# Eight of the sixteen 1/rms products of a layer move to GpSimd, and four plain up-projection pairs stand where five stood

## The chip, the cores and the metric

The kernel runs on all 8 cores of one Trainium2 chip. The metric is the device time in microseconds of the slowest core. The cores exchange nothing; each works on its own rows.

## What is computed

Two layers of a decoder trunk, for prompt rows and for sampled rows with their old states. The part that matters here is the second half of a layer, the gated ConvFFN:

```
x  = x + mix @ w_out                        # (T, 2048)
h2 = rmsnorm(x, norm2_g)                    # x * r * g, r = 1/rms of the row
up = h2 @ w_up                              # (T, 11264): two sides of 5632
up_c, new_ffn = causal_dwconv(st_ffn, up, ffn_conv_w)    # width 3 along the rows
act = silu(up_c[..., :5632]) * up_c[..., 5632:]
x  = x + act @ w_down
```

## The kernel before

Each core holds its rows transposed: features on the 128 partitions, T = 1200 rows (W = 1170 used here) along the free dimension. `hB` is x times the gain in bf16, 16 chunks of 128 features, without the 1/rms factor; `R0` is that factor, float32, one value for each row, repeated on all partitions.

The up-projection goes through 44 pairs f of 128 feature columns, side 0 and side 1, of 22 pairs in each of two parts. The first `NPLAIN` pairs are plain: `proj` multiplies raw `hB` with the weights (48 matmuls of 390 rows into one of two PSUM tiles, banks 0 to 2 and 3 to 5 in turn), and VectorE multiplies by `R0` while it takes the result out of PSUM (the eviction, line 1432). All later pairs go by Strassen's scheme: seven products P1 to P7 of half the size (112 matmuls of 293 rows for both sides together) in place of eight. These need quarters of the true h2, with 1/rms in them, and differences of the quarters. `normalised` (line 1172) makes them on VectorE as a list of steps: 16 products of `hB` and `R0` (line 1182; quarters B11, T1, B21, B22, four products each, 128 x 1172 elements) and 8 differences of 128 x 2344 elements (line 1187; T3, T1, T2, T4). The steps are dealt out among the work of the plain pairs by `some(n)`: two ahead of the first, one behind each eviction, two or one behind each convolution, and all that is left behind the first convolution of the last plain pair, where `weight_sums` follows with four sums of the first Strassen unit's weights (lines 1200 to 1209).

The order of work on an engine is the order in which it is written; waits on semaphores tie the engines together. PE's first Strassen product waits for the last difference:

```
                if part == 0:
                    pe.wait_ge(*dve_done.at("T", l))
                first_product(l, part, units[0])
                middle_products(l, part, units[0])
```

Strassen's products use PSUM by pairs of banks: pair k is banks 2k and 2k + 1. `pairs_of` gives each unit its three pairs, (0, 1, 2) or (3, 2, 1) in turn, in such a way that the last unit of a part leaves the tiles free that the down-projection takes. `claim` makes PE wait for whoever still has to read the banks.

The convolution of one side is ScalarE's first tap (line 958) and four SCALAR_TENSOR_TENSOR on VectorE (line 1149); `gated` multiplies the two sides (line 1244). GpSimd only issues the weight loads, in the order in which PE uses them, into a ring of ten halves (line 559): a load waits until PE has left its place.

Of the kernel before, what the change touches and what calls it, by code (L numbers as in the profile page):

```python
# [10 lines left out]
MUL, ADD, SUB = ALU.mult, ALU.add, ALU.subtract  # L11
# [8 lines left out]
HC = 586  # L20
# [1 line left out]
NCORES = 8  # L22
NHALF = 10
NF = 44
NPLAIN = 5
UPS = [(0, 22), (22, 44)]
DOWNS = [[(0, 22), (22, 22)], [(0, 22), (22, 18)]]
F_ROW, NF_ROW = 40, 4
# [2 lines left out]
T = NP + NS  # L31
KEEP = 30
W = T - KEEP
LO_GLU, LO_SHORT, LO_POOL = (0, 30), (27, 30), (15, 30)
LO = 30
FIRST = 32
# [104 lines left out]
def _emit(nc, book):  # L141
# [254 lines left out]
    def strassen(part):  # L396

        return [f for f in range(*UPS[part]) if f >= NPLAIN]

    def pairs_of(part, f):  # L400

        odd = (f - strassen(part)[0] + 1 - part) % 2
        return (3, 2, 1) if odd else (0, 1, 2)

    def state_rows(n):
# [141 lines left out]

    @block.gpsimd
    def _(pool):
        for n, (key, src, nk, _freed) in enumerate(loads):  # L550
            kind, l, i = key[:3]
            if 1 < n < 5:
                pool.wait_ge(*x_in[5 * n - 5].at("start"))
            if kind == "G" and i == 0 and l > 0:
                pool.wait_ge(*pe_done.at("Q", l - 1, 0))
            half, before = place[key]
            for ended in before:
                pool.wait_ge(*pe_done.at(*ended))
            pool.dma_start(out=wr[:, half * 8:half * 8 + nk, :], in_=src).then_inc(*w_in[half].hit(*key))  # L559
            if kind == "A" and i == 1:  # L560
                pool.dma_start(out=poolw[:], in_=pool_w_d[l].rearrange("g c d -> c g d")).then_inc(*pw_in.hit(l))
            if key[:3] == ("D", LAST, 1) and key[3] in row_after:
                if key[3] == row_after[0]:
                    for dc in range(12, 16):
                        pool.wait_ge(*x_out[dc].at("D", LAST, 0))
                k = row_after.index(key[3])
                r = (F_ROW + k) * 128
                pool.dma_start(out=wrow[:, k, :], in_=w_down_d[LAST, r:r + 128, :]).then_inc(*wrow_in.hit(k))
# [568 lines left out]
    def _(v):  # L1137
# [34 lines left out]

        def normalised(l):

            quarters = ((B11, 0, 0), (T1, 0, W - HC), (B21, 8, 0), (B22, 8, W - HC))
            for q, (dst, k0, c0) in enumerate(quarters):
                for k in range(0, 8, 2):
                    if q == 0 and k == 0:
                        for dc in range(16):
                            v.wait_ge(*x_out[dc].at("O", l))  # L1180
                    r = R0[:, LO + c0:LO + c0 + HC].unsqueeze(1).to_broadcast([128, 2, HC])
                    v.tensor_tensor(out=dst[:, k:k + 2, :], in0=hB[:, k0 + k:k0 + k + 2, c0:c0 + HC], in1=r, op=MUL).then_inc(*dve_done.hit("q", l, q, k))  # L1182
                    yield
# [69 lines left out]
        for l in range(DEPTH):  # L1253
# [159 lines left out]
            v.wait_ge(*fvec_in.at(l))  # L1413
            v.wait_ge(*act_done.at("R", "S", 2 * l + 1))
            if l == 0:
                v.tensor_tensor(out=R0[:, LO:FIRST], in0=R0[:, LO:FIRST], in1=first2, op=MUL).then_inc(*dve_done.hit())
            else:
                v.memset(R0[:, LO:FIRST], 0.0).then_inc(*dve_done.hit())
            v.wait_ge(*dve_done.last())
            steps = normalised(l)  # L1420

            def some(n):
                for _ in range(n):
                    next(steps, None)

            some(2)
            for f in range(NPLAIN):
                for side in range(2):
                    key = ("U", l, f, side)
                    free_rows(l, f, side)  # L1430
                    v.wait_ge(*pe_done.at(*key))
                    v.tensor_tensor(out=by3(E[side][:, 0:W]), in0=spread(tile_of[key], W), in1=by3(R0[:, LO:T]), op=MUL).then_inc(*dve_done.hit("ev", *key))  # L1432
                    some(1)
                    ffn_conv(l, f, side)
                    if f == NPLAIN - 1 and side == 0:
                        some(24)
                        weight_sums(l, NPLAIN)
                    some(2 - side)
                gated(l, f)
            for part, (lo, hi) in enumerate(UPS):  # L1440
                units = strassen(part)
# [116 lines left out]
```

## Time and profile before

| | us |
|---|---|
| median of 3 timed runs | 3051.08 |
| lowest and highest | 3045.64, 3052.74 |
| the profiled execution's own time | 3045.52 |
| its span, first to last instruction, slowest core | 3044.0 |
| spans of the 8 cores | 3012.4 to 3044.0 |
| TensorE busy | 2894.3 (95%) |
| VectorE busy | 1753.7 (58%) |
| ScalarE busy | 917.7 (30%) |
| GpSimd busy | 497.5 (16%) |

The profile is one execution, and its rows are those of the slowest core, core 3. PE is TensorE, DVE VectorE, ACT ScalarE, POOL GpSimd, SP the sync engine's queue. Busy shares are averages over very different stages. In layer 0 the plain pairs run from 504 to 591 us, in layer 1 from 1966 to 2052 us.

### The profile page before, as it was taken

To read this page: it belongs to the slowest core of one execution; us is meant where nothing else is said; L and a number is where in the kernel's file an instruction comes from. 1 tells how busy PE (TensorE), PEld (TensorE's weight loads), DVE (VectorE), ACT (ScalarE), POOL (GpSimd) and SP (SyncE) were. 2 spreads that over 40 slices of the span, in tenths; PEclk is the share of its full clock that TensorE was granted. 3 is DMA by queue.
4 is the path that set the end of the run, shared out by engine and by line. 5 is a ranking of instruction groups with operands and counts; after the bars stand their busy time and mean duration, and the time that the engine had idled before them with its cause. 6 is when DMAs were issued, how large, how long until landed. Compare 5 with 4: busy or idle time off the path is not lost.

```text
span 3044.0 us, 53056 instructions; the slowest of 8 cores (3012.4 to 3044.0 us)
## 1 busy us (share of the span) xinstructions
PE 2894.3 (95%) x20174; PEld 1889.0 (62%) x20174; DVE 1753.7 (58%) x1949; ACT 917.7 (30%) x1486; POOL 497.5 (16%) x506
## 2 busy tenths in 40 slices
PE   3999989899999999999999998999998999999598
PEld 1555555577755677765555555557775567777355
DVE  3886424988821488862268752298883128887013
ACT  5212123245500245442221212224551004454003
POOL 1111111122211222211111111112221122221010
PEclk9999999999999999999999999999999999999799
DMA  9876899587799987879997689967878998886983
GB/s 190 126 91 70 140 186 119 60 81 74 98 136 166 138 78 77 83 100 164 173 156 106 71 112 198 136 64 71 77 76 136 173 144 84 79 77 67 195 90 126
DMA packets 806293, 348.89 MB, mean 115 GB/s; under 512 B 755636, under 2 KB 773420, under 8 KB 804652
## 3 DMA queue, kind: packets, MB, share of 16 engines
q0 software_dynamic: 746848, 191.14, 71.7%
q1 hardware_dynamic: 49872, 145.68, 15.9%
q10 hardware_dynamic: 9324, 8.68, 1.3%
q8 instruction: 165, 2.70, 0.4%
q14 instruction: 84, 0.69, 0.1%
HBM read 461.07 MB, written 64.94 MB: 173 GB/s over the span
## 4 chain that ended last, share of the span: by engine, by line
PE 84%; DMA 7%; DVE 5%; issue 4%; ACT 1%; DVEq 0%; POOL 0%; ACTq 0%; POOLq 0%
PE ps L708 35%; PE ps L765 20%; PE ps L623 18%; PE ps L831 6%; DMA sb_wr<-w_down 3%; DMA sb_wr<-w_out 3%; DMA sb_wr<-w_in 1%; PE ps L684 1%; PE ps L867 1%; DVE sb_ar L1149 1%; DVE sb_big L1182 1%; DVE sb_ar L1432 1%; PE ps L638 1%; PE ps L860 1%; DVE sb_big L1187 0%
## 5 line engine op out<-in xcount | busy, mean ns | idle before, releaser
L708 PE MATMUL ps<-sb_big,sb_ws 128*128 128x293 bf16 x4992 | 675.0, 289 | 0.0
L1149 DVE SCALAR_TENSOR_TENSOR sb_ar<-sb_ar,sb_vecs 128x1040 f32<-128x1040 f32 (+1 forms) x752 | 571.1, 822 | 32.5 <-ACT sb_ar L958 16.4
L708 PEld LDWEIGHTS ps<-sb_big,sb_ws 128*128 128x128 bf16 x4992 | 489.2, 98 | 148.6
L765 PE MATMUL ps<-sb_mix,sb_wr 128*128 128x390 bf16 x3072 | 528.7, 330 | 42.1 <-DMA sb_wr<-w_down 39.9
L623 PE MATMUL ps<-sb_big,sb_wr 128*128 128x390 bf16 (+6 forms) x3168 | 543.8, 330 | 5.3 <-DVE sb_hR L1159 1.8
L708 PE MATMUL ps<-sb_big,sb_wr 128*128 128x293 bf16 x3744 | 518.1, 290 | 13.5 <-DVE sb_big L1187 13.5
L765 PEld LDWEIGHTS ps<-sb_mix,sb_wr 128*128 128x128 bf16 x3072 | 300.6, 98 | 259.9 <-issue 50.3
L559 POOL DMA_DIRECT2D sb_wr<-w_up x332 | 295.5, 895 | 1009.7 <-PE ps L708 744.7
L708 PEld LDWEIGHTS ps<-sb_big,sb_wr 128*128 128x128 bf16 x3744 | 367.7, 98 | 126.3 <-issue 14.2
L623 PEld LDWEIGHTS ps<-sb_big,sb_wr 128*128 128x128 bf16 x3168 | 302.5, 98 | 230.1 <-issue 11.7
L964 ACT ACTIVATE sb_ar<-ps 128x586 f32<-128x586 f32 x234 | 154.6, 661 | 702.0 <-PE ps L708 611.3
L1159 DVE TENSOR_TENSOR sb_hR<-ps,sb_hR 128x1170 f32<-128x1170 f32 x48 | 66.1, 1377 | 415.6 <-PE ps L765 409.0
L831 PE MATMUL ps<-sb_mix,sb_wr 128*128 128x390 bf16 x1536 | 260.3, 331 | 16.9 <-DMA sb_wr<-w_out 15.1
L958 ACT ACTIVATE sb_ar<-sb_ar,sb_vecs 128x1040 f32<-128x1040 f32 (+1 forms) x188 | 218.9, 1164 | 139.7 <-DVE sb_ar L1432 71.8
L1159 DVE TENSOR_TENSOR sb_big<-ps,sb_big 128x1170 f32<-128x1170 f32 x46 | 63.3, 1377 | 329.4 <-PE ps L831 199.8
L831 PEld LDWEIGHTS ps<-sb_mix,sb_wr 128*128 128x128 bf16 x1536 | 150.0, 98 | 126.7 <-issue 22.7
L559 POOL DMA_DIRECT2D sb_wr<-w_down x64 | 83.8, 1309 | 659.9 <-PE ps L765 525.8
L765 PE MATMUL ps<-sb_hR,sb_wr 128*128 128x390 bf16 x960 | 170.9, 328 | 4.8 <-DVE sb_hR L1244 4.8
L623 PE MATMUL ps<-sb_hR,sb_wr 128*128 128x390 bf16 x960 | 163.5, 328 | 8.8 <-DVE sb_ar L1432 8.8
L559 POOL DMA_DIRECT2D sb_wr<-w_in x68 | 77.8, 1145 | 542.0 <-PE ps L663 213.6
L623 PEld LDWEIGHTS ps<-sb_hR,sb_wr 128*128 128x128 bf16 x960 | 92.5, 98 | 78.8 <-issue 14.6
L765 PEld LDWEIGHTS ps<-sb_hR,sb_wr 128*128 128x128 bf16 x960 | 93.3, 97 | 72.2 <-issue 5.9
(108 smaller groups left out, 2010.7 us busy)
## 6 DMA issues: line engine op xcount, KB each, us to landing
sb_wr<-w_up POOLq DMA_DIRECT2D x312, 256.0 KB, 5.9
sb_wr<-w_in POOLq DMA_DIRECT2D x68, 512.0 KB, 7.8
sb_wr<-w_down POOLq DMA_DIRECT2D x48, 704.0 KB, 13.9
sb_hR<-xres SPq DMA_DIRECT2D x48, 585.0 KB, 7.8
xres<-sb_hR SPq DMA_DIRECT2D x48, 585.0 KB, 9.3
xres<-sb_big SPq DMA_DIRECT2D x32, 585.0 KB, 10.1
sb_big<-xres SPq DMA_DIRECT2D x30, 585.0 KB, 15.2
sb_wr<-w_out POOLq DMA_DIRECT2D x32, 512.0 KB, 25.1
```

Source lines behind the costliest of these rows:

```text
L559: pool.dma_start(out=wr[:, half * 8:half * 8 + nk, :], in_=src).then_inc(*w_in[half].hit(*key))
L623: ins = pe.matmul(ps[:, p0:p0 + n], lhsT=wr[:, half * 8 + k, :], rhs=src[:, k, c0:c0 + n], start=(k == 0), stop=(k == 15))
L638: ins = pe.matmul(ps[:, p0:p0 + n], lhsT=wr[:, half * 8 + k, :], rhs=hA[:, k, c0:c0 + n], start=(k == 0), stop=(k == 15))
L684: ins = pe.matmul(ps[32 * j:32 * j + 32, p0:p0 + n], lhsT=tapm[:, 4 * q + j, :], rhs=slot(12 + j)[:, u:u + n], start=(q == 0), stop=(q == 7))
L708: ins = pe.matmul(ps[:, p0:p0 + HC // 2], lhsT=lhsT[:, k, :], rhs=rhs[:, k, c0:c0 + HC // 2], start=start and k == 0, stop=k == 7, skip_gr ...
L765: ins = pe.matmul(ps[:, p0:p0 + n], lhsT=wr[:, half * 8 + k, :], rhs=act_slot(f0 + k)[:, c0:c0 + n], start=(k == 0), stop=(k == nf - 1))
L831: ins = pe.matmul(ps[:, p0:p0 + n], lhsT=wr[:, half * 8 + k, :], rhs=slot(kslot[k])[:, c0:c0 + n], start=(j == 0), stop=(j == 15))
L860: pe.matmul(ps[0:n, kc * 128:kc * 128 + 128], lhsT=x_tile(("D", LAST, 1), kc)[:, c0:c0 + n], rhs=identF[:], is_transpose=True, start=(kc % ...
L958: act.activation(out=dst[:, lo:NK], in_=ext[:, e0:e0 + NK - lo], func=AF.Copy, scale=V((wname, 0), ci)).then_inc(*act_done.hit("t0", kind, ...
L964: act.activation(out=by2(dst), in_=two(ps), func=AF.Copy).then_inc(*act_done.hit(name, l, f))
L1149: v.scalar_tensor_tensor(out=d, in0=ext[:, at[t]:at[t] + dn], scalar=V((wname, t), ci), in1=d, op0=MUL, op1=ADD).then_inc(*dve_done.hit("c ...
L1159: v.tensor_tensor(out=by3(x), in0=spread(tile_of[key], W), in1=by3(x), op=ADD).then_inc(*dve_done.hit("ev", *key))
```

## The change

Products of the lower quarters B22 and B21, four each, are issued by GpSimd (`lower_quarters`): those of B22 behind the load of pair 2 side 0, those of B21 behind the load of pair 2 side 1. VectorE keeps the eight products of the upper quarters and all eight differences, and waits for GpSimd ahead of T3 (which reads B22) and of T4 (which reads B21). `NPLAIN` is 4: pair f = 4 becomes a Strassen unit. The steps are dealt out anew: three ahead of the first plain pair, then one behind each eviction and one behind each convolution. `pairs_of` is written so that the pairs of all other units stay what they were; unit 4 gets (0, 1, 2).

```diff
-NPLAIN = 5
+NPLAIN = 4
...
-        odd = (f - strassen(part)[0] + 1 - part) % 2
+        odd = (UPS[part][1] - f) % 2
...
     def _(pool):
+        def lower_quarters(l, dst, c0):
+
+            for k in range(0, 8, 2):
+                r = R0[:, LO + c0:LO + c0 + HC].unsqueeze(1).to_broadcast([128, 2, HC])
+                pool.tensor_tensor(out=dst[:, k:k + 2, :], in0=hB[:, 8 + k:10 + k, c0:c0 + HC], in1=r, op=MUL).then_inc(*pool_done.hit("q", l, c0, k))
...
+            if key == ("U", l, 2, 0):
+                pool.wait_ge(*dve_done.at("R0", l))
+                for dc in range(16):
+                    pool.wait_ge(*x_out[dc].at("O", l))
+                lower_quarters(l, B22, W - HC)
+            if key == ("U", l, 2, 1):
+                lower_quarters(l, B21, 0)
...
-            quarters = ((B11, 0, 0), (T1, 0, W - HC), (B21, 8, 0), (B22, 8, W - HC))
-            for q, (dst, k0, c0) in enumerate(quarters):
+            for q, (dst, c0) in enumerate(((B11, 0), (T1, W - HC))):
...
                 for k in (0, 4):
                     v.wait_ge(*dve_done.last())
+                    if k == 0 and name in ("T3", "T"):
+                        v.wait_ge(*pool_done.at("q", l, W - HC if name == "T3" else 0, 6))
...
-            some(2)
+            some(3)
             for f in range(NPLAIN):
...
-                    some(2 - side)
+                    some(1)
```

On GpSimd, at the end of layer 0's output projection, the rows before are (w_out and w_up are the weights of the output and the up-projection, sb_wr the ring):

```order
L559 DMA sb_wr<-w_out 128x16x128 x16
L559 DMA sb_wr<-w_up 128x16x128 x10
L559 DMA sb_wr<-w_up 128x8x128 x68
L559 DMA sb_wr<-w_down 128x22x128 x16
L559 DMA sb_wr<-w_up 128x8x128 x88
```

and now (sb_hR holds `hB`, sb_R is `R0`, sb_big holds the quarters):

```order
L566 DMA sb_wr<-w_out 128x16x128 x16
L566 DMA sb_wr<-w_up 128x16x128 x5
L555 TENSOR_TENSOR sb_big<-sb_hR,sb_R 128x1172 x4
L566 DMA sb_wr<-w_up 128x16x128
L555 TENSOR_TENSOR sb_big<-sb_hR,sb_R 128x1172 x4
L566 DMA sb_wr<-w_up 128x16x128 x2
L566 DMA sb_wr<-w_up 128x8x128 x72
```

The eight products stand between the fifth, the sixth and the seventh load of the up-projection; the loads behind them are two whole ones fewer and four halves more.

On VectorE, at the start of layer 0's plain pairs, from the two columns of `R0` that are set first to the second eviction (sb_ar holds the evicted rows and the convolutions), before:

```order
L1416 TENSOR_TENSOR sb_R<-sb_R,sb_cst 128x2
L1182 TENSOR_TENSOR sb_big<-sb_hR,sb_R 128x1172 x2
L1432 TENSOR_TENSOR sb_ar<-ps,sb_R 128x1170
L1182 TENSOR_TENSOR sb_big<-sb_hR,sb_R 128x1172
L1149 SCALAR_TENSOR_TENSOR sb_ar<-sb_ar,sb_vecs 128x1040
L1149 SCALAR_TENSOR_TENSOR sb_ar<-sb_ar,sb_vecs 128x128
L1149 SCALAR_TENSOR_TENSOR sb_ar<-sb_ar,sb_vecs 128x1040
L1149 SCALAR_TENSOR_TENSOR sb_ar<-sb_ar,sb_vecs 128x128
L1182 TENSOR_TENSOR sb_big<-sb_hR,sb_R 128x1172 x2
L1432 TENSOR_TENSOR sb_ar<-ps,sb_R 128x1170
```

and now:

```order
L1431 TENSOR_TENSOR sb_R<-sb_R,sb_cst 128x2
L1195 TENSOR_TENSOR sb_big<-sb_hR,sb_R 128x1172 x3
L1447 TENSOR_TENSOR sb_ar<-ps,sb_R 128x1170
L1195 TENSOR_TENSOR sb_big<-sb_hR,sb_R 128x1172
L1163 SCALAR_TENSOR_TENSOR sb_ar<-sb_ar,sb_vecs 128x1040
L1163 SCALAR_TENSOR_TENSOR sb_ar<-sb_ar,sb_vecs 128x128
L1163 SCALAR_TENSOR_TENSOR sb_ar<-sb_ar,sb_vecs 128x1040
L1163 SCALAR_TENSOR_TENSOR sb_ar<-sb_ar,sb_vecs 128x128
L1195 TENSOR_TENSOR sb_big<-sb_hR,sb_R 128x1172
L1447 TENSOR_TENSOR sb_ar<-ps,sb_R 128x1170
```

One product moved from behind the convolution to ahead of the first eviction; up to the second eviction their number is the same.

Further on in VectorE's order, around the eviction of the eighth projection (pair 3 side 1), before:

```order
L1432 TENSOR_TENSOR sb_ar<-ps,sb_R 128x1170
L1187 TENSOR_TENSOR sb_big<-sb_big 128x2344
L1149 SCALAR_TENSOR_TENSOR sb_ar<-sb_ar,sb_vecs 128x1040
L1149 SCALAR_TENSOR_TENSOR sb_ar<-sb_ar,sb_vecs 128x128
L1149 SCALAR_TENSOR_TENSOR sb_ar<-sb_ar,sb_vecs 128x1040
L1149 SCALAR_TENSOR_TENSOR sb_ar<-sb_ar,sb_vecs 128x128
L1187 TENSOR_TENSOR sb_big<-sb_big 128x2344 x2
L1432 TENSOR_TENSOR sb_ar<-ps,sb_R 128x1170
```

and now:

```order
L1447 TENSOR_TENSOR sb_ar<-ps,sb_R 128x1170
L1202 TENSOR_TENSOR sb_big<-sb_big 128x2344
L1163 SCALAR_TENSOR_TENSOR sb_ar<-sb_ar,sb_vecs 128x1040
L1163 SCALAR_TENSOR_TENSOR sb_ar<-sb_ar,sb_vecs 128x128
L1163 SCALAR_TENSOR_TENSOR sb_ar<-sb_ar,sb_vecs 128x1040
L1163 SCALAR_TENSOR_TENSOR sb_ar<-sb_ar,sb_vecs 128x128
L1215 TENSOR_TENSOR sb_ws<-sb_wr 128x1024
L1216 TENSOR_TENSOR sb_ws<-sb_wr 128x1024
L1218 TENSOR_TENSOR sb_ws<-sb_ws,sb_wr 128x1024
L1224 TENSOR_TENSOR sb_ws<-sb_wr,sb_ws 128x1024
L1447 TENSOR_TENSOR sb_ar<-ps,sb_R 128x1170
```

The four sums of weights, which before stood ahead of the tenth eviction, now stand ahead of the eighth, behind the last difference.

## Rows read from the trace of the kernel before

**Rows 1.** The page: busy shares, and the chain that ended last by engine.

```profile
PE 2894.3 (95%) x20174; PEld 1889.0 (62%) x20174; DVE 1753.7 (58%) x1949; ACT 917.7 (30%) x1486; POOL 497.5 (16%) x506
...
PE 84%; DMA 7%; DVE 5%; issue 4%; ACT 1%; DVEq 0%; POOL 0%; ACTq 0%; POOLq 0%
```

**Rows 2.** The costliest groups: busy us, mean ns, idle before, releaser.

```profile
L708 PE MATMUL ps<-sb_big,sb_wr 128*128 128x293 bf16 x3744 | 518.1, 290 | 13.5 <-DVE sb_big L1187 13.5
```

**Rows 3.** Timeline of PE, layer 0: start, us, work, idle before and releaser.

```profile
512.65 8.18 PE L623 MATMUL ps<-sb_hR,sb_wr 128*128 128x390 bf16 x48
523.07 8.17 PE L623 MATMUL ps<-sb_hR,sb_wr 128*128 128x390 bf16 x48 [2.24 <-DVE sb_ar L1432]
...
556.91 8.18 PE L623 MATMUL ps<-sb_hR,sb_wr 128*128 128x390 bf16 x48 [0.28 <-DVE sb_ar L1432]
...
582.66 8.18 PE L623 MATMUL ps<-sb_hR,sb_wr 128*128 128x390 bf16 x48 [0.58 <-DVE sb_ar L1432]
597.75 4.08 PE L708 MATMUL ps<-sb_big,sb_wr 128*128 128x293 bf16 x16 [6.91 <-DVE sb_big L1187]
601.62 5.06 PE L708 MATMUL ps<-sb_big,sb_ws 128*128 128x293 bf16 x32
606.51 2.20 PE L708 MATMUL ps<-sb_big,sb_wr 128*128 128x293 bf16 x16
```

**Rows 4.** Timelines of VectorE and PE, layer 1, the same place.

```profile
2042.79 1.37 DVE L1432 TENSOR_TENSOR sb_ar<-ps,sb_R 128x1170 f32<-128x1170 f32 x1
...
2059.06 4.08 PE L708 MATMUL ps<-sb_big,sb_wr 128*128 128x293 bf16 x16 [6.59 <-DVE sb_big L1187]
```

**Rows 5.** Timeline of VectorE, layer 0's plain pairs.

```profile
518.97 2.67 DVE L1182 TENSOR_TENSOR sb_big<-sb_hR,sb_R 128x1172 bf16<-128x1172 bf16 x2 [1.56 <-issue]
521.55 1.37 DVE L1432 TENSOR_TENSOR sb_ar<-ps,sb_R 128x1170 f32<-128x1170 f32 x1
522.84 1.37 DVE L1182 TENSOR_TENSOR sb_big<-sb_hR,sb_R 128x1172 bf16<-128x1172 bf16 x1
524.28 3.04 DVE L1149 SCALAR_TENSOR_TENSOR sb_ar<-sb_ar,sb_vecs 128x1040 f32<-128x1040 f32 x4
...
572.38 1.37 DVE L1432 TENSOR_TENSOR sb_ar<-ps,sb_R 128x1170 f32<-128x1170 f32 x1
573.86 1.38 DVE L1187 TENSOR_TENSOR sb_big<-sb_big 128x2344 bf16<-128x2344 bf16 x1
...
581.14 1.37 DVE L1432 TENSOR_TENSOR sb_ar<-ps,sb_R 128x1170 f32<-128x1170 f32 x1
...
596.00 1.38 DVE L1187 TENSOR_TENSOR sb_big<-sb_big 128x2344 bf16<-128x2344 bf16 x1 [0.17 <-DVE sb_ar L1149]
597.30 0.68 DVE L1200 TENSOR_TENSOR sb_ws<-sb_wr 128x1024 bf16<-128x1024 bf16 x1
...
599.90 1.37 DVE L1432 TENSOR_TENSOR sb_ar<-ps,sb_R 128x1170 f32<-128x1170 f32 x1
```

**Rows 6.** Stretches of layer 0: us, busy us of each engine, granted clock, DMA.

```profile
531.00:590.00 59.00, 56.63 (x334) 32.03 (x333) 57.14 (x56) 16.02 (x32) 10.42 (x11) 1.00 0.67 68
...
597.70:601.60 3.90, 3.85 (x16) 2.39 (x17) 3.47 (x5) 0.23 (x1) 0.00 (x0) 0.50 0.00 0
601.60:606.50 4.90, 4.90 (x33) 3.50 (x32) 3.70 (x5) 1.89 (x4) 0.00 (x0) 0.82 0.00 0
```

**Rows 7.** The chain that ended last, 1000 to 1340 us: start, us, what.

```profile
1026.11 299.48 PE ps L708 x2352
```

**Rows 8.** Timeline of GpSimd, layer 0: its weight loads.

```profile
512.85 1.15 POOL L559 DMA_DIRECT2D sb_wr<-w_up  x1 [6.86 <-PE ps L653]
...
531.80 1.14 POOL L559 DMA_DIRECT2D sb_wr<-w_up  x1 [9.11 <-PE ps L623]
540.25 1.14 POOL L559 DMA_DIRECT2D sb_wr<-w_up  x1 [7.31 <-PE ps L623]
```

**Rows 9.** DMA issues from 440 to 620 us: count, KB each, us to landing.

```profile
sb_wr<-w_up POOLq DMA_DIRECT2D x10, 512.0 KB, 8.4
```

More of the change, by code:

```diff
@@ L236, in _emit @@
     dve_done = sig("vector_done")
+    pool_done = sig("gpsimd_done")
     ident_in = sig("ident_landed", 16)
@@ L1181, in normalised @@
                     r = R0[:, LO + c0:LO + c0 + HC].unsqueeze(1).to_broadcast([128, 2, HC])
-                    v.tensor_tensor(out=dst[:, k:k + 2, :], in0=hB[:, k0 + k:k0 + k + 2, c0:c0 + HC], in1=r, op=MUL).then_inc(*dve_done.hit("q", l, q, k))
+                    v.tensor_tensor(out=dst[:, k:k + 2, :], in0=hB[:, k:k + 2, c0:c0 + HC], in1=r, op=MUL).then_inc(*dve_done.hit("q", l, q, k))
                     yield
@@ L1415, in _ @@
             if l == 0:
-                v.tensor_tensor(out=R0[:, LO:FIRST], in0=R0[:, LO:FIRST], in1=first2, op=MUL).then_inc(*dve_done.hit())
+                v.tensor_tensor(out=R0[:, LO:FIRST], in0=R0[:, LO:FIRST], in1=first2, op=MUL).then_inc(*dve_done.hit("R0", l))
             else:
-                v.memset(R0[:, LO:FIRST], 0.0).then_inc(*dve_done.hit())
+                v.memset(R0[:, LO:FIRST], 0.0).then_inc(*dve_done.hit("R0", l))
             v.wait_ge(*dve_done.last())
```

## The prediction

> **What bounds the kernel now.** I read the page's shares first, then the costliest groups, then the chain of waits, then the timelines around the one stage that the change touches. TensorE is busy for 95% of the span and the chain that ended last is 84% PE [rows 1]: only where PE waits, or where its matmuls themselves change, can time move. One group of waits belongs to our stage: the first Strassen matmuls sat idle 13.5 us behind VectorE's line 1187 [rows 2], 6.91 us in layer 0 and 6.59 us in layer 1 [rows 3, 4].
>
> The reader is to see in the timelines that in the plain stage VectorE leads, not PE. A plain projection is 48 matmuls in 8.17 us, yet each waits another 0.28 to 0.58 us for an eviction of line 1432 [rows 3]. VectorE has next to no idle: from 518.97, where the first 1/rms product starts, it issues back to back until 597.4 [rows 5]. Per projection it does an eviction (pitch 1.29 us, 521.55 to 522.84), one step of the operand work, a convolution (3.04), one or two more steps and, every second time, the gating. A product has a pitch of 1.29 (two in 518.97 to 521.55), a difference about 1.48 with its drain (572.38 to 573.86 for an eviction that one follows) [rows 5]. So the start of the Strassen part is the end of a sum on VectorE, and any microsecond put into that queue comes out on PE.
>
> After the idle stretch PE also runs at the lower clock: the granted clock is 0.50 from 597.7 to 601.6 and 0.82 until 606.5, against 1.00 in the busy stretch before the wait [rows 6]. That is 1.2 GHz, then a mix, then 2.4 GHz again, and 16 matmuls take 4.08 us where later ones take 2.20 [rows 3]. The change keeps a wait of several microseconds at this place (below), so I leave this loss as it is.
>
> **The change, part by part.**
>
> *One plain pair less, one Strassen unit more.* A unit is 112 matmuls; 2352 of them took 299.48 us [rows 7], 21 units at 14.26 us. The two projections that it replaces took 8.45 to 8.75 us each with their waits [rows 3]. This alone would be worth about 3 us a layer, if the start of the Strassen part moved with PE.
>
> *VectorE's queue, if GpSimd does not disturb it.* Before, the eviction of the eighth projection (f=3, side 1) starts at 581.14, with 16 products and 4 differences ahead of it [rows 5]. Now 8 products and 8 differences stand ahead, and the four sums of weights too, since the last plain pair is now f=3. Products: -8 x 1.29 = -10.3. Differences: +4 x 1.48 = +5.9. Weight sums: +2.60 (597.30 to 599.90 [rows 5]). The eviction starts at 579.3 and ends at 580.7. The last difference ends about 573.5 (3.2 of convolution and 2.6 of sums ahead of 579.3).
>
> *Where PE waits next.* The third product ahead of the first eviction makes the third projection start 1.3 us later, 524.4 in place of 523.07; six projections at about 8.06 then end at 572.7. T is there at 573.5, but that is not what counts. The first unit is now f=4, an even distance from the end, so its P1 goes to PSUM pair 0 and P7 to pair 1, where the unit that came first before used pairs 3 and 2. Counting the tiles handed out, layer 0's last plain projection sits in banks 0 to 2: P1 must wait for its eviction, behind the weight sums, and starts at 580.8. In layer 1 the turn is the other way: P1 is free at T, and P7 (banks 2 and 3) waits for the eviction. Layer 0: 580.8 + 14.26 = 595.1 where unit f=5 now starts at 597.75 [rows 3]: 2.7 us gained. Layer 1: the same eviction starts at 2042.79 before, so at 2041.0 now and ends at 2042.4; P7 starts at 2042.5, as if P1 had started 2.04 earlier at 2040.4; plus 14.26 is 2054.7 against 2059.06 [rows 4]: 4.4 us gained. Undisturbed, the change gains 7.1 us.
>
> *The eight products on GpSimd.* The trace has no GpSimd arithmetic, only its DMA issues of 1.14 us [rows 8]. The nearest row is the same product on VectorE, 1.37 us for 1172 elements [rows 5]; I take that as the lower end. For the upper end I take 3.4 (two and a half times it). If GpSimd has to fetch its two inputs one after the other, it is twice the row, 2.74, which I use. The Trainium skill, GPSIMD Engine Reference, § 3.1, gives about 2.6 cycles per element for a two-input operation and 4497 ns for 2048 elements, an estimate of 2.57 us here. No row of this trace shows it.
>
> *What these products do to VectorE.* This decides. Every VectorE instruction of this stage but the eviction reads two tensors from SBUF: products, differences, the four SCALAR_TENSOR_TENSOR of a convolution, gating, weight sums. GpSimd's products read two tensors from the same SBUF, hR and R0. The lower bound of the disturbance is nothing, the upper one is that the engines take turns: a VectorE instruction waits for a whole product of GpSimd. The nearest rows are the weight issues that lie beside VectorE's work (531.80, 540.25), and VectorE's 1.37 and 3.04 do not grow there [rows 5, 8]; but these issues read no tensor, so they say little. What the rows do settle is the break-even: 7.1 us over 16 products is 0.44 us. If VectorE loses more than 0.44 us per product of GpSimd, out of a possible 1.37 to 3.4, the change is no gain. VectorE has no idle here in which such a loss could vanish. So I take turns as the likeliest case. Then a layer loses 8 x 2.74 = 21.9, less 1.3 for one eviction beside which a product runs free, since an eviction's large input comes from PSUM and not from SBUF (ps,sb_R [rows 5]): 20.6 us. GpSimd itself finishes four products in about 4 x (2.74 + 1.3) = 16 us, the eight with the load between them by 553. The first four are wanted by the first difference and the last four by the seventh, both later still, so the new waits on its semaphore cost nothing.
>
> The Trainium skill, SBUF — State Buffer, § Who interferes with whom, says that a VectorE instruction with two SBUF inputs contends with a GpSimd instruction that reads SBUF, and that the second to start waits for the whole of the first. It speaks against this change; with its 2.57 us a layer would lose about 19.3 and the sum would be 3077. No row here shows either engine waiting for the other so far.
>
> *Loads queued behind the products.* The sixth projection's load (f=2, side 1) was issued at 512.85 and is now behind four products, at 535 with turns; 8.4 us to land [rows 8, 9] makes 543.5, against a projection that starts at 548.6 or later. The next (f=3, side 0) goes out at about 552.4 and lands at 560.8; undisturbed PE would want it at 556.7, but with turns VectorE holds PE back some 20 us by then. Hidden.
>
> **The sum.** Profiled execution 3045.5 us (span 3044.0), -7.1 + 2 x 20.6 = +34.1: 3079.6. I say 3079. The three timed runs have a median of 3051.1, 5.6 above the profiled one, so the timed median may come out a few microseconds above my figure. With a product at 1.37 the loss is 9.7 a layer and the time 3058; at 3.4 it is 25.9 and 3090.
>
> **Rivals.**
> 1. *No interference* (ends on the other side). VectorE runs at its old durations beside GpSimd: 3045.5 - 7.1 = 3038.4, 0.23% faster. For it: nothing in the rows shows the two engines in each other's way. Against it: no row could. It decides below 0.44 us lost per product. Chance 0.22, of which rather more than half would measure as faster.
> 2. *GpSimd gives way for the most part*. VectorE loses something like 1 us a product, since its instructions follow each other with a pitch shorter than their duration (1.29 to 1.37) and leave GpSimd few openings: +16 - 7 = +9, about 3055; should GpSimd be starved past its loads, PE waits for weights and the end is the same side. Chance 0.15.
> 3. *Slow products, late weights, no interference*. From 3.5 us a product the load of f=3 side 0 lands after 556.7; with some 6 us of slack before the eviction that PE waits for, it costs from 4.3 us on, 8 us per further microsecond and layer: at 5.0 about 3045.5 - 7.1 + 11 = 3049. Chance 0.05.
> Turns keep 0.55; the remaining 0.03 is for what I do not see.
>
> **How the numbers follow.** A measurement here tells 0.2% (6 us) from no change. Faster: 0.15 of rival 1. Same: its other 0.07, 0.03 of rival 3 and 0.01 of the rest, 0.11. Slower: turns, rival 2 and what is left, 0.74. The likeliest of these cases is also the one that gives the time. The likeliest case's own range is 3057 to 3091. To leave out no more than 2 in 10 the whole range must reach rival 1: 3037 to 3091.
>
> **What would show it.** In the new profile: GpSimd's products as rows of about 2.7 us; VectorE's two-input rows beside them stretched from 1.37 to 3 or 4 us or held off by as much, evictions not; the eviction of f=3 side 1 ending near 601 in layer 0; the first Strassen matmul right behind it in layer 0 and, in layer 1, P1 earlier and a wait ahead of P7. If VectorE's rows keep 1.29 to 1.37 beside GpSimd's, I am wrong and rival 1 holds; if PE waits for sb_wr, it is rival 3.

## The result and the profile after

The changed kernel is slower: ratio of the times 1.008, 95% interval 1.0061 to 1.0100, that is +24.4 us (18.6 to 30.5) on a median of 3049.7. In some executions of both kernels one die showed a lower granted clock and took longer; the comparisons and the rows below leave such runs and dies out, which is why the plain median of all runs of the changed kernel (3316.9) is not used. The rows of after are of core 3, which starts the stage 2.7 us earlier than the trace of before, so I compare distances from the start of VectorE's first 1/rms product.

The page's chain by engine (to be held against [rows 1]):

```profile
PE 82%; DMA 9%; DVE 5%; issue 3%; ACT 1%; SPq 0%; DVEq 0%; POOL 0%; ACTq 0%; POOLq 0%
```

Its groups of matmuls (busy us, mean ns, idle before, releaser; against [rows 2]):

```profile
L722 PE MATMUL ps<-sb_big,sb_ws 128*128 128x293 bf16 x5120 | 692.5, 289 | 4.3 <-DVE sb_ar L1447 4.3
L722 PE MATMUL ps<-sb_big,sb_wr 128*128 128x293 bf16 x3840 | 528.8, 289 | 6.9 <-DVE sb_ar L1447 6.9
L637 PE MATMUL ps<-sb_hR,sb_wr 128*128 128x390 bf16 x768 | 137.8, 342 | 32.5 <-DVE sb_ar L1447 32.5
```

The 13.5 us behind the last difference are gone. In their place the Strassen matmuls wait 4.3 + 6.9 = 11.2 us for an eviction (L1447), and the plain projections wait 32.5 us for evictions. So PE no longer loses its time in one place at the end of the stage, but mostly at its beginning. The timeline of GpSimd in layer 0 (start, work, what; against [rows 8]) and then that of VectorE (against [rows 5]):

```profile
515.81 12.63 POOL L555 TENSOR_TENSOR sb_big<-sb_hR,sb_R 128x1172 bf16<-128x1172 bf16 x4 [12.54 <-issue]
528.38 1.21 POOL L566 DMA_DIRECT2D sb_wr<-w_up  x1
529.62 9.24 POOL L555 TENSOR_TENSOR sb_big<-sb_hR,sb_R 128x1172 bf16<-128x1172 bf16 x4
538.81 2.35 POOL L566 DMA_DIRECT2D sb_wr<-w_up  x2
```

```profile
516.25 10.00 DVE L1195 TENSOR_TENSOR sb_big<-sb_hR,sb_R 128x1172 bf16<-128x1172 bf16 x3 [1.56 <-issue]
526.17 1.36 DVE L1447 TENSOR_TENSOR sb_ar<-ps,sb_R 128x1170 f32<-128x1170 f32 x1
527.46 2.23 DVE L1195 TENSOR_TENSOR sb_big<-sb_hR,sb_R 128x1172 bf16<-128x1172 bf16 x1
529.61 12.09 DVE L1163 SCALAR_TENSOR_TENSOR sb_ar<-sb_ar,sb_vecs 128x1040 f32<-128x1040 f32 x4
541.80 1.38 DVE L1195 TENSOR_TENSOR sb_big<-sb_hR,sb_R 128x1172 bf16<-128x1172 bf16 x1
...
545.83 3.04 DVE L1163 SCALAR_TENSOR_TENSOR sb_ar<-sb_ar,sb_vecs 128x1040 f32<-128x1040 f32 x4
...
592.04 1.37 DVE L1447 TENSOR_TENSOR sb_ar<-ps,sb_R 128x1170 f32<-128x1170 f32 x1
```

As long as GpSimd has products, VectorE's two-input work is stretched: three products take 10.00 us instead of 3.96 (two of 1.29 and one of 1.37), the fourth 2.23 instead of 1.37, the first convolution 12.09 instead of 3.04. From 541.80 on everything has its old length. The eviction, whose large input comes from PSUM, never changes (1.36). A product on GpSimd takes 9.24 / 4 = 2.31 us when the four run back to back.

The eviction that decides (f=3, side 1) starts 592.04 - 516.25 = 75.79 us after the first product, where the forecast without disturbance has 579.34 - 518.97 = 60.37. VectorE has lost 15.4 us. PE shows it as follows, layer 0 and then layer 1 (against [rows 3, 4]):

```profile
527.68 9.94 PE L637 MATMUL ps<-sb_hR,sb_wr 128*128 128x390 bf16 x48 [9.57 <-DVE sb_ar L1447]
544.61 42.06 PE L637 MATMUL ps<-sb_hR,sb_wr 128*128 128x390 bf16 x240 [7.00 <-DVE sb_ar L1447]
593.55 3.46 PE L722 MATMUL ps<-sb_big,sb_wr 128*128 128x293 bf16 x16 [6.88 <-DVE sb_ar L1447]
596.85 4.24 PE L722 MATMUL ps<-sb_big,sb_ws 128*128 128x293 bf16 x32
600.93 2.20 PE L722 MATMUL ps<-sb_big,sb_wr 128*128 128x293 bf16 x16
...
2070.76 2.20 PE L722 MATMUL ps<-sb_big,sb_wr 128*128 128x293 bf16 x16
2077.28 5.87 PE L722 MATMUL ps<-sb_big,sb_ws 128*128 128x293 bf16 x32 [4.32 <-DVE sb_ar L1447]
2083.00 2.20 PE L722 MATMUL ps<-sb_big,sb_wr 128*128 128x293 bf16 x16
```

In layer 0 the first Strassen matmul starts 0.14 us behind the end of that eviction (593.41); in layer 1 P1 goes earlier and P7 waits. Both are the turns of the PSUM pairs that the prediction counted out. From the first product, layer 0's Strassen part starts after 77.30 us (before: 78.78) and then has one unit of 14.26 more to do. Its first 48 matmuls take 7.38 us (593.55 to 600.93) instead of 8.76 (597.75 to 606.51 [rows 3]), so layer 0 is -1.48 + 14.26 - 1.38 = 11.4 us longer. For layer 1, counted to the start of P2, it is 83.38 against 87.01, plus 14.26: 10.6 us. Together 22.0, against the 24.4 (18.6 to 30.5) of the times: the stage accounts for the result.

### The profile page after: what moved, and what is told of

The parts are those of the page before. It is cut to its first block, busy times and chain, and to the rows that moved or that the text cites. A ratio compares the mean times of both kernels' runs of the same rounds, so it can differ in the third digit from the quotient of the medians.

```text
span 3253.0 us, 53242 instructions; the slowest of 8 cores (3046.7 to 3253.0 us)
## 1 busy us (share of the span) xinstructions
PE 3100.9 (95%) x20206; PEld 1973.4 (61%) x20206; DVE 1770.0 (54%) x1943; ACT 920.8 (28%) x1494; POOL 544.9 (17%) x526
## 4 chain that ended last, share of the span: by engine, by line
PE 87%; DMA 6%; DVE 3%; issue 2%; ACT 1%; DVEq 0%; POOL 0%; ACTq 0%; POOLq 0%
PE ps L722 36%; PE ps L779 20%; PE ps L637 20%; PE ps L845 7%; DMA sb_wr<-w_down 3%; DMA sb_wr<-w_out 2%; DMA sb_wr<-w_in 1%; PE ps L698 1%; DVE sb_ar L1163 1%; PE ps L881 1%; PE ps L652 1%; DVE sb_big L1195 1%; PE ps L874 1%; DVE sb_ar L1447 0%; PE ps L677 0%
## 5 line engine op out<-in xcount | busy, mean ns | idle before, releaser
L722 PE MATMUL ps<-sb_big,sb_ws 128*128 128x293 bf16 x5120 | 736.3, 302 | 4.8 <-DVE sb_ar L1447 4.8
L722 PEld LDWEIGHTS ps<-sb_big,sb_ws 128*128 128x128 bf16 x5120 | 520.8, 102 | 181.0 <-issue 5.1
L1163 DVE SCALAR_TENSOR_TENSOR sb_ar<-sb_ar,sb_vecs 128x1040 f32<-128x1040 f32 (+1 forms) x752 | 588.3, 844 | 31.0 <-ACT sb_ar L972 16.4
L637 PE MATMUL ps<-sb_big,sb_wr 128*128 128x390 bf16 (+6 forms) x3168 | 596.2, 352 | 4.4 <-DVE sb_ar L1353 2.0
L779 PE MATMUL ps<-sb_mix,sb_wr 128*128 128x390 bf16 x3072 | 554.9, 342 | 41.5 <-DMA sb_wr<-w_down 38.8
L722 PE MATMUL ps<-sb_big,sb_wr 128*128 128x293 bf16 x3840 | 560.1, 301 | 1.8 <-DVE sb_ar L1447 1.6
L637 PEld LDWEIGHTS ps<-sb_big,sb_wr 128*128 128x128 bf16 x3168 | 319.0, 103 | 263.6 <-issue 34.2
L779 PEld LDWEIGHTS ps<-sb_mix,sb_wr 128*128 128x128 bf16 x3072 | 311.1, 101 | 274.5 <-issue 50.1
L722 PEld LDWEIGHTS ps<-sb_big,sb_wr 128*128 128x128 bf16 x3840 | 389.6, 101 | 133.2 <-issue 2.6
L845 PE MATMUL ps<-sb_mix,sb_wr 128*128 128x390 bf16 x1536 | 284.9, 353 | 8.0 <-DMA sb_wr<-w_out 8.0
L845 PEld LDWEIGHTS ps<-sb_mix,sb_wr 128*128 128x128 bf16 x1536 | 159.0, 104 | 133.4 <-issue 12.0
L779 PEld LDWEIGHTS ps<-sb_hR,sb_wr 128*128 128x128 bf16 x960 | 97.2, 101 | 75.4 <-issue 3.5
L637 PEld LDWEIGHTS ps<-sb_hR,sb_wr 128*128 128x128 bf16 x768 | 81.0, 106 | 96.8 <-issue 40.2
```

The source lines that it names most:

```text
L637: ins = pe.matmul(ps[:, p0:p0 + n], lhsT=wr[:, half * 8 + k, :], rhs=src[:, k, c0:c0 + n], start=(k == 0), stop=(k == 15))
L722: ins = pe.matmul(ps[:, p0:p0 + HC // 2], lhsT=lhsT[:, k, :], rhs=rhs[:, k, c0:c0 + HC // 2], start=start and k == 0, stop=k == 7, skip_gr ...
L779: ins = pe.matmul(ps[:, p0:p0 + n], lhsT=wr[:, half * 8 + k, :], rhs=act_slot(f0 + k)[:, c0:c0 + n], start=(k == 0), stop=(k == nf - 1))
L845: ins = pe.matmul(ps[:, p0:p0 + n], lhsT=wr[:, half * 8 + k, :], rhs=slot(kslot[k])[:, c0:c0 + n], start=(j == 0), stop=(j == 15))
L1163: v.scalar_tensor_tensor(out=d, in0=ext[:, at[t]:at[t] + dn], scalar=V((wname, t), ci), in1=d, op0=MUL, op1=ADD).then_inc(*dve_done.hit("c ...
```

## The experiments

All of them are compared with the kernel before. "Start of the Strassen part" is again the distance from VectorE's first 1/rms product to the first Strassen matmul in layer 0, 78.78 us before.

**Four plain pairs alone** (all products stay on VectorE). Its PSUM turns are those of the change:

```
-NPLAIN = 5
+NPLAIN = 4
...
-        odd = (f - strassen(part)[0] + 1 - part) % 2
+        odd = (UPS[part][1] - f) % 2
```

> The kernel before with four plain pairs alone: all sixteen products stay on VectorE, nothing on GpSimd. Both theories agree on the queue of VectorE, which is where they should be tied to a number: the eviction of pair 3 side 1 starts 10.3 us later than the 579.3 worked out for the undisturbed change, ends near 591 in layer 0, and the first Strassen matmul follows it. With the added unit of 14.26 us that is 7.6 us lost in layer 0 and 5.9 in layer 1: +13.5 us, ratio 1.004. If fewer plain pairs are a gain by themselves, and the whole loss of the change came from GpSimd, the ratio would be below 1.

Measured 1.0036 (1.0001 to 1.0072). The timeline, VectorE's rows of products and of the last eviction, and then PE's:

```profile
518.51 2.67 DVE L1182 TENSOR_TENSOR sb_big<-sb_hR,sb_R 128x1172 bf16<-128x1172 bf16 x2 [1.57 <-issue]
...
589.55 1.37 DVE L1432 TENSOR_TENSOR sb_ar<-ps,sb_R 128x1170 f32<-128x1170 f32 x1
```

```profile
591.07 4.08 PE L708 MATMUL ps<-sb_big,sb_wr 128*128 128x293 bf16 x16 [17.99 <-DVE sb_ar L1432]
```

The eviction starts 71.04 us after the first product; the prediction's sum gives 60.4 plus eight products of 1.29 back on VectorE, 70.7. So the arithmetic of VectorE's queue holds to 0.4 us when nothing disturbs it. The eight products then moved to GpSimd (after, 75.79) made this eviction 4.8 us later, not 10.3 earlier. So of the change's +0.8% the fewer pairs, with every product left on VectorE, are 0.4%, and the move adds about as much again.

**Five plain pairs, products on GpSimd** (against the changed kernel):

```
-NPLAIN = 4
+NPLAIN = 5
...
-            some(3)
+            some(2)
...
-                    some(1)
+                    some(2 - side)
```

> The other part alone: eight products on GpSimd as in the change, but five plain pairs and the steps dealt out as before. Taking turns (VectorE loses some 15 us a layer to eight products of GpSimd, as the changed kernel's rows show, and saves 10.3): +5 us a layer, +10 us in all, ratio 1.003, evictions and all rows without GpSimd beside them at their old durations. No interference (the loss of the change comes from the four plain pairs): -10 us a layer minus what PE then bounds, ratio below 0.995.

Measured 1.0058 (1.0031 to 1.0084): slower, as turns have it, and more than I expected. The Strassen part starts after 87.12 us, +8.3, where eight products saved (10.3) and 15.4 lost would give +5.1. PE's timeline shows why:

```profile
535.81 10.01 PE L637 MATMUL ps<-sb_hR,sb_wr 128*128 128x390 bf16 x48 [6.13 <-DVE sb_ar L1447]
...
556.26 34.07 PE L637 MATMUL ps<-sb_hR,sb_wr 128*128 128x390 bf16 x192 [10.44 <-DVE sb_ar L1447]
...
614.93 2.20 PE L722 MATMUL ps<-sb_big,sb_wr 128*128 128x293 bf16 x16
```

PE waits 16.6 us at the beginning and then has work for the rest (556.26 to 614.93 is 58.7 us, seven projections at 8.17 are 57.2): VectorE is done with its last difference at 592.2, 22.7 us before PE is through the ten projections. What PE lost early cannot be made up by a VectorE that has become free later.

**What GpSimd does beside an unchanged VectorE.** Three kernels leave before as it is and add, at the place of the moved products, eight GpSimd instructions a layer whose output nobody uses (it is written over). They differ in the last line below, which is the products' own; in its place stand a `tensor_copy` of the same part of hB, or a `memset` of the same room. The differences that write this room later wait for GpSimd first; no such wait shows in the trace of the products:

```
+            room = T2 if c0 else T4
+            for k in range(0, 8, 2):
+                r = R0[:, LO + c0:LO + c0 + HC].unsqueeze(1).to_broadcast([128, 2, HC])
+                pool.tensor_tensor(out=room[:, k:k + 2, :], in0=hB[:, 8 + k:10 + k, c0:c0 + HC], in1=r, op=MUL).then_inc(*pool_done.hit("q", l, c0, k))
```

> The kernel before, plus eight products on GpSimd at the places of the change, into room that VectorE writes later; VectorE still does all sixteen, so nothing is saved and only the disturbance is added. Turns: VectorE's queue and the first Strassen matmul come some 15 us later in each layer, +31 us, ratio 1.010. No interference: the products lie on an idle engine and the weight loads behind them have 10 us to spare, ratio 1.000.

> As the run with eight added products, but each is a copy of one tensor of the same size, bf16 to bf16, so GpSimd reads one tensor of SBUF and not two. If what VectorE waits for is GpSimd's reading of SBUF, it waits for a copy just as for a product, and the loss is the copies' own duration: with a copy at 1.0 to 1.5 us, 8 to 12 us a layer, ratio 1.005 to 1.008. If only instructions with two inputs get in each other's way, the ratio is 1.000.

> As the run with eight added copies, but GpSimd only writes the same rooms (zeros) and reads nothing. If VectorE waits for GpSimd's reads, nothing is lost: ratio 1.000, VectorE's rows at 1.37 beside the memsets. If any GpSimd arithmetic on SBUF, or the weight loads that stand behind it, were the cost, the loss would be like that of the copies: ratio 1.004.

Measured:

| added, 8 a layer | GpSimd's own time without waits, us a layer | Strassen part starts later by | ratio |
|---|---|---|---|
| products | 18.5 (8 x 2.31 of after) | 18.2 | 1.0118 (1.0070 to 1.0166) |
| copies | 9.4 (8 x 1.17) | 5.6 | 1.0040 (1.0011 to 1.0069) |
| memsets | 8.3 | -0.1 | 1.0006 (0.9976 to 1.0037) |

The products' timeline of VectorE:

```profile
525.08 6.55 DVE L1197 TENSOR_TENSOR sb_big<-sb_hR,sb_R 128x1172 bf16<-128x1172 bf16 x2 [1.57 <-issue]
...
534.99 14.30 DVE L1164 SCALAR_TENSOR_TENSOR sb_ar<-sb_ar,sb_vecs 128x1040 f32<-128x1040 f32 x4
...
603.13 1.38 DVE L1449 TENSOR_TENSOR sb_ar<-ps,sb_R 128x1170 f32<-128x1170 f32 x1
```

Two products take 6.55 us instead of 2.67, and the eviction of f=3 side 1 starts 78.05 us after the first one instead of 62.17: +15.9, nearly what the change itself loses (15.4). The Strassen part moves by 18.2. The other 2.3 us are not the products': on this core TensorE ran at a lower clock and, not VectorE, ended the stage. PE:

```profile
553.50 68.72 PE L638 MATMUL ps<-sb_hR,sb_wr 128*128 128x390 bf16 x336 [10.48 <-DVE sb_ar L1449]
622.04 2.59 PE L723 MATMUL ps<-sb_big,sb_wr 128*128 128x293 bf16 x16
```

Seven projections take 68.72 us where seven at 8.17 are 57.2; the granted clock is 0.81 from 570 to 622 us, and 1.00 before in the like stretch [rows 6]. VectorE's last difference ends at 620.16 here, of which 0.88 is a wait for PE; without it that end comes 15.8 us later than before. The ratio of 1.0118 may carry some of the clock too: twice 15.9 us would be 1.010. The copies, two views of GpSimd (the second of the group's first copy alone) and one of VectorE:

```profile
530.14 6.58 POOL L555 COPY sb_big<-sb_hR 128x1172 bf16<-128x1172 bf16 x4
```

```profile
530.14 1.17 POOL L555 COPY sb_big<-sb_hR 128x1172 bf16<-128x1172 bf16 x1
```

```profile
530.19 6.67 DVE L1163 SCALAR_TENSOR_TENSOR sb_ar<-sb_ar,sb_vecs 128x1040 f32<-128x1040 f32 x4
```

Copies read the same 1172 elements, but one tensor instead of two. The group's first takes 1.17 us; the 6.58 of four hold their waits for VectorE as well. They too hold VectorE up (a convolution of 6.67 instead of 3.04), for less of their own time than the products: 5.6 of 9.4 us against 15.9 of 18.5. The memsets only write, and VectorE does not notice them. GpSimd and VectorE beside them:

```profile
512.66 4.14 POOL L555 MEMSET sb_big<- 128x1172 bf16 x4
```

```profile
513.25 3.04 DVE L1163 SCALAR_TENSOR_TENSOR sb_ar<-sb_ar,sb_vecs 128x1040 f32<-128x1040 f32 x4
```

A convolution that lies wholly inside the four memsets keeps its 3.04 us. So it is not GpSimd being busy, nor its writing into SBUF, that costs, but its reading there. Nor is it that both read the same tensor: the stretched convolutions read sb_ar and sb_vecs, the copies sb_hR. Products against memsets settle rival 1.

**The same product where VectorE isn't the bound.** One product beside each of the units f=8 to 15 of the first half, 16 in the kernel, again with unused output:

```
+            if kind == "W" and 8 <= i < 16 and key[3:] == (0, 1):
...
+                r = R0[:, LO:LO + HC].unsqueeze(1).to_broadcast([128, 2, HC])
+                pool.tensor_tensor(out=hR[:, 17560:17560 + 2 * HC].rearrange("p (a b) -> p a b", a=2), in0=B11[:, 0:2, :], in1=r, op=MUL).then_inc(*pool_done.hit("late", l, i))
```

> The kernel before, plus eight products of the same size on GpSimd in each layer, but one at a time in the Strassen stage, behind the loads of pairs 8 to 15, where VectorE is idle for a third of the time and PE leads. Turns with slack: each holds one VectorE instruction for up to 2.3 us, the slack of that stage takes most of it, ratio 1.000 to 1.002, TensorE's 21 units still near 14.26 us each. If GpSimd arithmetic cost the same wherever it lies: 8 x 2.3 x 2 = 37 us, ratio 1.012.

Measured 1.0077 (1.0044 to 1.0111), which I had not expected. The timelines of VectorE (with a product of GpSimd beside it, 633.12 to 635.48; a convolution, and its second instruction alone) and of PE, and then the waits of PE from 633 to 770 us (waits in us, count, longest):

```profile
630.80 6.32 DVE L1157 SCALAR_TENSOR_TENSOR sb_ar<-sb_ar,sb_vecs 128x1040 f32<-128x1040 f32 x4 [0.17 <-DVE sb_ar L1157]
```

```profile
632.02 3.62 DVE L1157 SCALAR_TENSOR_TENSOR sb_ar<-sb_ar,sb_vecs 128x128 f32<-128x128 f32 x1
```

```profile
640.37 2.20 PE L715 MATMUL ps<-sb_big,sb_wr 128*128 128x293 bf16 x16 [1.41 <-DVE sb_ar L1236]
```

```profile
PE ps L715 <- DVE sb_ar L1236: 10.4, 8, 1.4
```

This product stretches a convolution by 3.3 us (3.03 to 6.32), the next by 3.0, both more than their own 2.36: the small instruction began 1.1 us ahead of the product and yet ended behind it. At the next release of a PSUM pair PE then waits 1.1 to 1.4 us. That is 1.3 of the product's 2.36 us, and with the 10.2 us of layer 1 it is 20.6 us in all, against 23.5 in the times (13 to 34). The stretch from 633 to 780 us of before and then of this kernel (us, busy of PE, PEld, DVE, ACT, POOL, clock, DMA share, GB/s) shows what misled me:

```profile
633.00:780.00 147.00, 147.00 (x1157) 112.99 (x1155) 124.03 (x167) 73.66 (x136) 37.02 (x43) 1.00 0.84 81
```

```profile
633.00:780.00 147.00, 136.59 (x1064) 103.48 (x1063) 138.34 (x154) 66.89 (x121) 50.98 (x45) 1.00 0.76 73
```

VectorE is busy 84% there (124.03 of 147.00), so I counted 23 us of slack over the stretch. But the slack that counts is that between one eviction and the matmuls that want its PSUM pair: 3.3 us of delay and 1.41 us of waiting leave 1.9 us for it.

**Making the products cheaper on VectorE instead.** ScalarE writes a bf16 copy of 1/rms, and all 16 products read it. This rounds 1/rms to bf16 for the Strassen quarters, here and in the next two:

```
+    rB = fin_n[:, 1200:1200 + T]
...
+            act.activation(out=rB[:, LO:T], in_=R0[:, LO:T], func=AF.Copy).then_inc(*act_done.hit("rB", l))
...
-                    r = R0[:, LO + c0:LO + c0 + HC].unsqueeze(1).to_broadcast([128, 2, HC])
+                    r = rB[:, LO + c0:LO + c0 + HC].unsqueeze(1).to_broadcast([128, 2, HC])
```

> A version that takes the same load off VectorE without GpSimd: ScalarE makes a bf16 copy of 1/rms, and the sixteen products on VectorE read two bf16 tensors, as the differences do, which do 2344 elements in 1.38 us. Five plain pairs. The copy rounds 1/rms to bf16 for the Strassen part. A product should take 0.7 in place of 1.37: 16 x 0.67 = 10.7 us off VectorE's queue, the last difference ends near 587 in layer 0, PE ends the tenth projection at 588.9 and bounds, the wait of 6.9 us and the half clock behind it (2.6 us) go: -11 us a layer, -22 us, ratio 0.993. If the queue of VectorE is not what bounds the start of the Strassen part, the ratio stays at 1.000.

Measured 0.9945 (0.9909 to 0.9980), faster than before. VectorE and PE:

```profile
531.11 0.76 DVE L1186 TENSOR_TENSOR sb_big<-sb_hR,sb_ar 128x1172 bf16<-128x1172 bf16 x1
532.55 3.04 DVE L1152 SCALAR_TENSOR_TENSOR sb_ar<-sb_ar,sb_vecs 128x1040 f32<-128x1040 f32 x4 [0.68 <-ACT sb_ar L959]
```

```profile
600.87 4.08 PE L709 MATMUL ps<-sb_big,sb_wr 128*128 128x293 bf16 x16 [5.27 <-DVE sb_big L1191]
```

A product takes 0.76 us instead of 1.37, yet the Strassen part starts only 6.4 us earlier (72.42) and not 16 x 0.61 = 9.8. With a shorter step ahead of it, a convolution waits 0.68 us for ScalarE's first tap. The wait ahead of the first Strassen matmul (5.27 us) and the slow matmuls behind it (4.08 us for 16), both of which I expected to go, are still there.

**The cheap products with four plain pairs**, the last two evictions brought ahead of their convolutions:

```
-NPLAIN = 5
+NPLAIN = 4
...
+                    evict(f, side)
+                    some(2)
                     ffn_conv(l, f, side)
...
+                    some(1 if side else 2)
                 gated(l, f)
+            evict(NPLAIN - 1, 0)
+            some(24)
+            evict(NPLAIN - 1, 1)
+            weight_sums(l, NPLAIN)
+            for side in range(2):
+                ffn_conv(l, NPLAIN - 1, side)
+            gated(l, NPLAIN - 1)
```

> The same with four plain pairs, and the eviction of the last plain projection moved ahead of the weight sums and both last convolutions, so that neither the queue nor the banks hold PE. P1 should start at 575 in layer 0 in place of 597.75, less the added unit of 14.26: -8.5 us, and the half clock gone: -11 a layer, ratio 0.993, level with five plain pairs. If fewer plain pairs are worth their 3 us each once VectorE is out of the way, it is a little below the run with five.

Measured 0.9975 (0.9954 to 0.9995), less of a gain than expected. PE's timeline:

```profile
582.02 4.08 PE L709 MATMUL ps<-sb_big,sb_wr 128*128 128x293 bf16 x16 [4.63 <-DVE sb_ar L1435]
590.85 2.20 PE L709 MATMUL ps<-sb_big,sb_ws 128*128 128x293 bf16 x16 [2.46 <-ACT sb_ar L965]
```

The Strassen part starts after 56.10 us, 70.36 with the extra unit, 8.4 better than before and as expected. But the 16 matmuls behind the wait still take 4.08 us, which I expected to go, and 2.46 us go in a new wait for ScalarE, whose quarter now stands behind the taps of the late convolutions.

**The cheap products with five pairs, two steps ahead of each convolution instead of one:**

```
-                    some(1)
+                    some(2)
                     ffn_conv(l, f, side)
                     if f == NPLAIN - 1 and side == 0:
-                        some(24)
                         weight_sums(l, NPLAIN)
-                    some(2 - side)
+                    some(1 - side)
```

> The bf16 copy of 1/rms with five plain pairs again, and the steps dealt out so that two stand behind each eviction, ahead of the convolution. With one there, the run before lost 0.68 us a convolution to ScalarE's first tap, since a product is too short now to cover it. The queue of VectorE should shrink by another 4.8 us a layer, to 67 us from the first product to the last difference; PE's ten projections then end at about the same moment, and its wait ahead of the first Strassen matmul (5.3 us in that run) and the half clock behind it should be gone: ratio near 0.990. If the short products were covered already, or PE were slowed elsewhere, it stays at 0.9945.

Measured 0.9937 (0.9921 to 0.9953), the best of all versions, though its interval overlaps that of the plain bf16 copy. PE:

```profile
530.72 64.27 PE L624 MATMUL ps<-sb_hR,sb_wr 128*128 128x390 bf16 x384 [1.86 <-DVE sb_ar L1436]
594.83 2.20 PE L709 MATMUL ps<-sb_big,sb_wr 128*128 128x293 bf16 x16
598.13 2.20 PE L709 MATMUL ps<-sb_big,sb_ws 128*128 128x293 bf16 x16 [1.11 <-DVE sb_ws L1205]
602.91 2.20 PE L709 MATMUL ps<-sb_big,sb_ws 128*128 128x293 bf16 x16 [2.59 <-ACT sb_ar L965]
```

PE now runs through the plain stage into the Strassen part without a break and starts it 11.8 us earlier (66.99), at full clock: 16 matmuls in 2.20 us. In this trace VectorE's first product itself starts 0.85 us later behind the two columns of `R0` than before (2.57 us in place of 1.72), so the net gain is 10.9. PE then waits for the weight sums and for ScalarE's quarter, 3.7 us a layer that were covered before; they are 0.24% of the time, most of what is missing to 0.990.

**Shorter GpSimd products.** The changed kernel with each product cut in two (16 of 586 elements a layer):

```
-            for k in range(0, 8, 2):
+            for k in range(8):
...
+                pool.tensor_tensor(out=dst[:, k:k + 1, :], in0=hB[:, 8 + k:9 + k, c0:c0 + HC], in1=r, op=MUL).then_inc(*pool_done.hit("q", l, c0, k))
...
```

> The changed kernel with each of GpSimd's eight products cut in two, 586 elements each, sixteen instructions. If VectorE loses what GpSimd is busy, however that is cut, the ratio to the kernel before stays at 1.008, and GpSimd's two groups take 10 to 13 us as before. If a waiting VectorE instruction gets in after each GpSimd instruction, more of them get through during a group, the groups take longer on GpSimd (each half lets one of VectorE's through, up to 8 x 1.1 us more) and VectorE's queue loses no more than before: 1.008 or a little less. If starting an instruction on GpSimd costs much, the ratio rises above 1.010.

Measured 1.0093 (1.0072 to 1.0114), the changed kernel's 1.008 (1.0061 to 1.0100) within it. GpSimd and PE:

```profile
530.54 15.39 POOL L555 TENSOR_TENSOR sb_big<-sb_hR,sb_R 128x586 bf16<-128x586 bf16 x8 [12.54 <-issue]
```

```profile
608.92 3.82 PE L722 MATMUL ps<-sb_big,sb_wr 128*128 128x293 bf16 x16 [6.51 <-DVE sb_ar L1447]
```

The second group takes 9.80 us, where four uncut ones take 9.24. The Strassen part starts after 77.93 us (77.30 uncut). More and shorter turns cost VectorE no less: with these products, what counts is the time that GpSimd needs for them in all.

## Why the prediction was right in kind and too high in size

**VectorE's queue sets the end of the stage: right.** Undisturbed, its sum fits to 0.4 us (four plain pairs alone: 71.04 against 70.7).

**PSUM turns and the next wait: right.** P1 behind the eviction in layer 0, P7 behind it in layer 1, in the rows of after.

**Turns, not free overlap: right, and shown by the added instructions.** Added products cost VectorE 15.9 us a layer, memsets nothing. Rival 1 falls: its place, the rows of 1.29 to 1.37 beside GpSimd's, are 2.23 to 3.51 there. Rival 2's 1 us a product falls as well: VectorE loses 15.4 / 8 = 1.9 us a product, of 2.31.

**Loads behind the products: hidden, right.** They were issued at 528.38 and 538.81 (forecast: 535 and 552.4), and PE has no wait for sb_wr in either layer's stage; rival 3 needed 3.5 us a product.

**The loss of VectorE, 20.6 us a layer: too high, and this is the step that failed.** It is 15.4 in layer 0 and 15.8 in layer 1. Two of its terms were off. The product on GpSimd takes 2.31 to 2.32 us, not 2.74, which is 8 x 0.42 x 2 = 6.7 us of the forecast. What lies free beside VectorE is 18.5 - 15.4 = 3.1 us in layer 0 and 2.7 in layer 1, and not 1.3, which is 3.2 us in both together. The rows say where in layer 0: of the first group's 9.24 us VectorE lost 6.0 + 0.9, of the second group's 9.24 it lost 9.05. So 2.3 us of the room were in the first group: 1.3 for the eviction I counted, 0.44 by which GpSimd starts ahead of VectorE (515.81 and 516.25), and some 0.6 because the turns overlap a little. GpSimd's products start there at 518.12, 521.54 and 524.97, every 3.43 us, where 2.31 + 1.29 is 3.60. The three losses add up to 16.0; the queue behind them, up to the eviction of f=3 side 1, ran 0.6 shorter than the sum has it.

**The lower clock after the wait, left as it is: off by 2.2 us.** The granted clock in the first matmuls (the stretches of after, in the columns of [rows 6]):

```profile
593.60:596.80 3.20, 3.20 (x16) 2.04 (x17) 2.03 (x3) 1.48 (x3) 0.00 (x0) 0.59 0.66 93
596.90:600.90 4.00, 4.00 (x33) 3.09 (x32) 2.29 (x3) 0.66 (x1) 0.00 (x0) 1.00 0.14 33
```

After a wait of 6.88 us instead of 6.91 the clock is 0.59 and then 1.00, where before it was 0.50 and 0.82 [rows 6]. PE got 1.4 us back in layer 0 and 0.8 in layer 1. No run here shows why.

6.7 + 3.2 + 2.2 = 12.1 us, which is what the forecast of +34.1 was above the 22.0 that the stage shows. The measured +24.4 lies inside the range. The median of before, 3049.7, plus that is 3074, only 5.5 us under my 3079.6, and that closeness is luck: the times show 2.4 us more than the stage, and the forecast was built on a profiled execution of 3045.5, 4.2 us under that median.

The Trainium skill, SBUF — State Buffer, § Who interferes with whom, had spoken against the change, and the runs agree with it on which instructions contend: GpSimd's products (15.9 us) and copies (5.6) do, memsets (-0.1) don't, and evictions, with one SBUF input, keep 1.36 us. On who waits for whom they differ in places, which the last section shows. My estimate of 2.57 us from the Trainium skill, GPSIMD Engine Reference, § 3.1, is nearer to the measured 2.32 than my 2.74 was.

## What to carry to other kernels

Before work moves from a full queue of VectorE to GpSimd, ask whether VectorE's instructions beside it have two SBUF inputs and whether GpSimd's read SBUF at all: here a moved product saved 1.29 us on VectorE and took 1.9 us from it, and even where VectorE was busy only 84% of the time, 1.3 of 2.36 us came out on PE, because the slack at the place counts and not the average. First look for a cheaper form on the engine that is already full: a bf16 copy of the second input brought the same products from 1.37 to 0.76 us and, dealt out well, took 0.6% off where moving them added 0.8%, if the rounding may stand. After such a gain look at the next producers (here the weight sums and ScalarE's quarter), which the old wait had covered.

## What the hardware did that I had not expected

The turns come in two kinds. In the first group of four, products of both engines alternate: three VectorE products take 10.00 us, and from the second on each pair of turns lasts 3.43 us, a little less than one product of GpSimd (2.31) and one of VectorE (1.29). In the second group there was no turn for VectorE at all. The first SCALAR_TENSOR_TENSOR of a convolution by itself, in the timeline of after from 529.5 to 533:

```profile
529.61 10.36 DVE L1163 SCALAR_TENSOR_TENSOR sb_ar<-sb_ar,sb_vecs 128x1040 f32<-128x1040 f32 x1
```

It lasted through all four GpSimd products (529.62 to 538.86) and ended 1.1 us behind them; undisturbed, one of this size takes 1.30 us (630.80 in the run with late products). A wait for one product alone would have been 2.31.

The operation of VectorE does not decide between the two kinds. In the run with halved products the first group alternates with the convolution's instructions as well (one from 541.20 takes 2.34 us), and in the run with copies so does the second. What goes with the kind in these rows is who begins. Wherever the rows alternate, GpSimd's group begins first, by 0.05 us (copies, second group) to 0.45. Wherever an instruction of VectorE is held to the end of the group, it is VectorE's row that begins first: by 0.01 us in the changed kernel's layer 0, by 0.16 in the runs with five plain pairs, with added products and with halved ones, by 0.8 to 1.1 in the run with late products. VectorE waited in either case, only longer in the second. This is an order in the rows; no run set it on purpose, and differences of 0.01 us are small for it.
